# A hybrid decoder step on eight cores: row scatters and read back on other queues, four more gate jobs beside the recursion

**Trace summary.** The page is one execution under the profiler, slowest core; times in us unless marked ns, Lnnn a source line. Parts: engine busy times, 40 slices in busy tenths (PEclk is TensorE's granted clock), DMA queues, the critical chain, the costliest instruction groups (busy, mean ns, idle before and its releaser), DMA issues.

```text
span 562.1 us, 10322 instructions; the slowest of 8 cores (547.6 to 562.1 us)
## 1 busy us (share of the span) xinstructions
PE 510.8 (91%) x4351; PEld 482.0 (86%) x4351; DVE 253.3 (45%) x563; ACT 191.5 (34%) x446; POOL 67.0 (12%) x47
## 2 busy tenths in 40 slices
PE   1999999999998999783999999888989999999995
PEld 0778999999997989673778888768989999999995
DVE  2898558787877971014357634223051211110002
ACT  5823563565352131233365433226102211100001
POOL 0105033434430010120111111000000000000000
PEclk9999999999999999897899989977999999999998
DMA  8961128112145028959810002203999888878861
GB/s 215 285 138 41 36 45 221 39 38 58 38 131 153 36 68 154 297 136 208 263 38 2 2 11 97 83 20 98 281 334 352 285 296 293 294 266 283 285 213 38
DMA packets 42985, 86.76 MB, mean 154 GB/s; under 512 B 17868, under 2 KB 23932, under 8 KB 42748
## 3 DMA queue, kind: packets, MB, share of 16 engines
q1 hardware_dynamic: 38584, 80.26, 47.3%
q10 hardware_dynamic: 4356, 5.85, 4.0%
HBM read 81.13 MB, written 6.40 MB: 156 GB/s over the span
## 4 chain that ended last, share of the span: by engine, by line
PE 73%; DMA 13%; DVE 6%; ACT 4%; SPq 2%; POOL 1%; issue 1%; DVEq 0%; ACTq 0%; POOLq 0%
PE dense L894 27%; PE dense L887 21%; DMA wR<-in_wbig 9%; PE dense L877 6%; PE work L894 3%; DMA wR_late<-in_wbig 2%; PE dense L1024 2%; PE dense L1019 1%; PE dense L1013 1%; PE work L913 1%; DMA rc<-rows_r 1%; DVE wL L828 1%; ACT wH L820 1%; SPq L740 1%; POOL wL L824 1%
## 5 line engine op out<-in xcount | busy, mean ns | idle before, releaser
L887 PE MATMUL dense<-hH,wH 128*128 128x342 f32 (+3 forms) x288 | 93.3, 324 | 1.5 <-POOL wL L824 1.5
L887 PE MATMUL dense<-hL,wH 128*128 128x342 f32 (+3 forms) x288 | 91.7, 318 | 0.0
L887 PE MATMUL dense<-hH,wL 128*128 128x342 f32 (+3 forms) x288 | 91.6, 318 | 0.0
L887 PEld LDWEIGHTS dense<-hH,wH 128*128 128x128 f32 x288 | 54.8, 190 | 3.1 <-issue 2.2
L887 PEld LDWEIGHTS dense<-hL,wH 128*128 128x128 f32 x288 | 54.7, 190 | 0.2
L887 PEld LDWEIGHTS dense<-hH,wL 128*128 128x128 f32 x288 | 54.7, 190 | 0.0
L824 POOL TENSOR_TENSOR wL<-wR,wH 128x1024 fp32r<-128x1024 f32 x14 | 33.6, 2401 | 135.2 <-ACT wH L820 135.2
L1696 DVE SCALAR_TENSOR_TENSOR cv<-raw,cw_sb,cv 128x1031 f32<-128x1031 f32 x24 | 41.8, 1742 | 15.0 <-ACT cv L1239 14.5
L877 PE MATMUL dense<-wH,hH 128*128 128x256 f32 (+1 forms) x144 | 41.3, 287 | 7.0 <-DVE wL L828 7.0
L894 PE MATMUL dense<-hown,wR 128*128 128x132 f32 (+1 forms) x352 | 43.9, 286 | 0.9 <-DMA wR<-in_wbig 0.5
L894 PEld LDWEIGHTS dense<-hown,wR 128*128 128x128 f32 x352 | 42.7, 198 | 1.8 <-ACT gT L1210 1.4
(11 more groups left out here) (304 smaller groups left out, 907.3 us busy)
## 6 DMA issues: line engine op xcount, KB each, us to landing
wR<-in_wbig SPq DMA_DIRECT2D x86, 512.0 KB, 4.9
wR_late<-in_wbig SPq DMA_DIRECT2D x36, 512.0 KB, 4.9
rows<-in_x SPq DMA_DIRECT2D x4, 684.0 KB, 15.3
growb<-grow_d ACTq DMA_DIRECT2D x1, 1536.0 KB, 12.3
wR_late<-in_wbr SPq DMA_DIRECT2D x4, 384.0 KB, 7.4
wR<-in_wbr SPq DMA_DIRECT2D x4, 384.0 KB, 9.1
rows<-in_x SPq DMA_DIRECT2D x2, 688.0 KB, 7.3
out_win<-in_cw SPq DMA_DIRECT2D x2, 512.0 KB
```

The costliest lines, as they stand in the source:

```text
L887: ins = PE.matmul(bank[0:m, 0:hi - lo], x, y[:, k, lo:hi], start=(k == 0 and t == 0), stop=(k == KD - 1 and t == len(terms) - 1))
```

**Starting point.**

| | us |
|---|---|
| median of 3 runs (lowest, highest) | 564.97 (563.81, 588.36) |
| the profiled execution | 564.0 |
| its span, slowest core (1) | 562.1 |
| spans of cores 0 to 7 | 550.6, 562.1, 547.6, 558.4, 560.6, 550.0, 559.4, 549.7 |
| mean granted TensorE clock, lowest and highest core | 0.967, 0.978 |
| TensorE busy on core 1 | 510.8 (91%) |
| VectorE, ScalarE, GpSimd busy | 253.3, 191.5, 67.0 |
| chain that ended last | TensorE 73%, DMA 13%, VectorE 6%, ScalarE 4% |
| ScalarE's idle time ahead of the first value eviction after the blocks | 12.65 |
| one job of an own-token tile (16 recorded matmuls) | 1.80 |

**Task.**

```python
h = rms_norm(x, norm1)
proj = h @ w_in                      # q/k/v, z, a, b, q_b/k_b/v_b, gate_a, gate_b
# branch A: causal conv + SiLU on q/k/v, chunked gated delta rule with state S
a_mat = where(strict, einsum(kb, k) * decay, 0)
wu = triangular_solve(eye + a_mat, rhs)          # the inverse, then the recursion over chunks
v_new = u_c - w_c @ S; o_c = qg_c @ S + qk_c @ v_new; S = S * gl_c + kd_c.T @ v_new
o_a = rms_norm(o_a, gnorm_a) * silu(z)
# branch B: three groups, (window, dilation) = (128,1), (512,4), (2048,16)
o_b = sum_g weight_g * softmax(q k^T * scale + bias) v
merged = sigmoid(gate_a) * (o_a @ w_br_a) + sigmoid(gate_b) * (o_b @ w_br_b)
x = x + merged @ w_out
x = x + square(relu(rms_norm(x, norm2) @ w_up)) @ w_down
y = rms_norm(x, final_norm)
```

**Patch.** The row scatters (`rows_t`, `rows_r`) are issued by ScalarE after the last block step, no longer by SyncE. The third group's values are read back at the first `av` job of the second group, those of the second group after the last `av` job as before. The own keys and values, and the bias, cache and state loads, stand later in SyncE's order of tiles. Twelve jobs (4 z, 8 gates) are `EARLY`: the first eight in `work[2]` as before, the further four in `dense[0]` and `dense[1]`, once the attention steps are out of the order; two more gate jobs come in those banks behind the squares of the output.

```diff
-FILLERS = 8
+BESIDE, FILLERS = 8, 12
 EARLY = range(job_no("z", 0), job_no("z", 0) + FILLERS)
-JOB_BANK = [6 if n in EARLY else {"q": n % 2, "z": 2 + n % 2, "gate": 2 + n % 2}.get(job[0], n % 4) for n, job in enumerate(JOBS)]
+JOB_BANK = [6 if n in EARLY[:BESIDE] else {"q": n % 2, "z": 2 + n % 2, "gate": n % 2 if n < EARLY.stop + 2 else n % 4}.get(job[0], n % 4) for n, job in enumerate(JOBS)]
...
         if inverses and inverses[0] == ("qk", LASTU):
             before = len(order)
-            run_to(EARLY.stop)
+            run_to(EARLY[BESIDE])
...
-        if not queries_left and todo[at[0]][0] in EARLY:
+        if not queries_left and todo[at[0]][0] in (EARLY if not attention else EARLY[:BESIDE]):
             heads_of.append((todo[at[0]][1], EARLY_LATE, None))
...
     order.append(("osq",))
     after_osq = len(order)
+    if not attention:
+        run_to(max(EARLY.stop, todo[at[0]][0] + 2))
...
-            elif step < 4:
-
-                made, to, of = (("tv_made", rows_t, tv), ("rv_made", rows_r, blk_a))[step - 2]
-                sp.wait_ge(sem(made), 1)
-                for b in range(NB):
-                    sp.dma_start(to[b].rearrange("i n j -> n i j"), of[NUH * b:NUH * b + NUH].rearrange("n (i j) -> n i j", j=BLK)).then_inc(sem("rv_out"), 16)
...
-            steps_at = {AQV: (-1,), AQV + 2: (0, 1), AQV + 8: (2, 3), AQV + 11: (4,)}
+            steps_at = {AQV: (-1,), AQV + 2: (0, 1), AQV + 11: (4,)}
...
-            wait_emptied(sp, job_no("av", 2, True))
-            wait_emptied(sp, job_no("ak", 5, True))
-            for g in range(3):
-                (k_own and v_own)
             for w in range(Q0 + RAW, OUT):
                 load_tile(sp, w)
-                if w == Q0 + RAW + 1:
+                if w == Q0 + RAW + 6:
+                    wait_emptied(sp, job_no("av", 2, True))
+                    wait_emptied(sp, job_no("ak", 5, True))
+                    for g in range(3):
+                        (k_own and v_own, as before)
+                if w == Q0 + RAW + 4:
                     for dst, name in ((bias_s, "bias_s"), (kc, "kc"), (vc, "vc")):
...
-            if p == 0 and j == EARLY.stop:
+            if p == 0 and j == EARLY[BESIDE]:
+
+                pe.wait_ge(sem("pts_made"), 2)
+            if p == 0 and j == EARLY.stop + 2:
 
                 pe.wait_ge(sem("s_made"), NU)
                 pe.wait_ge(sem("o_out"), 2)
...
-                    wait_emptied(pe, EARLY[-1])
+                    wait_emptied(pe, EARLY[BESIDE - 1])
...
-            elif kind == "av" and j == job_no("av", 2, True):
-                act.wait_ge(sem("v_out"), 32)
-                for g, n in ((2, SMPU), (1, NCL)):
+            elif kind == "av" and j in (job_no("av", 1), job_no("av", 2, True)):
+                act.wait_ge(sem("v_out"), 16 * i)
+                for g, n in ((2, SMPU),) if i == 1 else ((1, NCL),):
...
+        def scatter_rows(act):
+            for made, to, of in (("tv_made", rows_t, tv), ("rv_made", rows_r, blk_a)):
+                act.wait_ge(sem(made), 1)
+                for b in range(NB):
+                    act.dma_start(to[b].rearrange("i n j -> n i j"), of[NUH * b:NUH * b + NUH].rearrange("n (i j) -> n i j", j=BLK)).then_inc(sem("rv_out"), 16)
...
+                elif ev == ("block", SUB + 8):
+                    scatter_rows(act)
```

More of the change, by code:

```diff
@@ L305, in ops @@
         if kind == "part":
-            before = [("S", SMPU), ("kd", SMPU)] if ev[2] == 0 and u == EARLY.stop else []
+            before = []
             if ev[2] == 0 and u in EARLY[1:]:
-                before = [("empty", u - 1)]
+                before = [("empty", u - 1 if u in EARLY[:BESIDE] else u - 2)]
             return [("pe", OWN * 4 / 2.4, before, ev)]
@@ L775, in program_sync @@
             sp.dma_start(dist[:], a["dist"]).then_inc(sem("dist_in"), 16)
-            wait_emptied(sp, job_no("av", 2, True))
-            wait_emptied(sp, job_no("ak", 5, True))
-            for g in range(3):
[L780 to L787, removed]
             for w in range(Q0 + RAW, OUT):
                 load_tile(sp, w)
-                if w == Q0 + RAW + 1:
+                if w == Q0 + RAW + 6:
+                    wait_emptied(sp, job_no("av", 2, True))
+                    wait_emptied(sp, job_no("ak", 5, True))
+                    for g in range(3):
+                        own = (KEY0[g] + NKEY[g]) // P - 1
+                        sp.dma_start(o["k_own"][g], kT[g][:, :, NKEY[g] - P:NKEY[g] + TSEQ]).then_inc(sem("out_done"), 16)
+                        if g == 2:
+                            sp.wait_ge(sem("v_out"), 32)
+                            sp.dma_start(o["v_own"][g, 0:P], v_d[g][PRE:TP]).then_inc(sem("out_done"), 16)
+                        else:
+                            sp.dma_start(o["v_own"][g, 0:P], vA[:, own]).then_inc(sem("out_done"), 16)
+                        sp.dma_start(o["v_own"][g, P:OWN], vS[:, g]).then_inc(sem("out_done"), 16)
+                if w == Q0 + RAW + 4:
                     for dst, name in ((bias_s, "bias_s"), (kc, "kc"), (vc, "vc")):
```

**Estimate beforehand.** The prediction took the slow cores (1, 3, 4, 6), where TensorE waits for weight tiles, to set the time. Its terms 4 + 1 + 6 + 5 - 1 = 15 us off gave 550 us, range 541 to 560.

**Effect.** Run time went down by 2.5%.

| | before | after |
|---|---|---|
| median (lowest, highest), us | 564.39 (561.92, 588.36) | 549.67 (548.44, 550.83) |
| ratio, 95% interval | | 0.9753 [0.9711, 0.9796] |
| span of the profiled execution, slowest core | 562.1 (core 1) | 546.5 (core 2) |
| spans of cores 0 to 7 | 550.6, 562.1, 547.6, 558.4, 560.6, 550.0, 559.4, 549.7 | 544.7, 546.3, 546.5, 541.3, 541.5, 545.3, 545.1, 541.1 |
| TensorE busy on that core | 510.8 (91%) | 507.0 (93%) |

One run of the kernel before, 588.36 us, fell in a slower state of the chip and is not in the ratio. By the ratio the kernel is 14 us faster, and its cores lie within 5.4 us of each other where they lay 14.5 us apart.

What follows compares the result with a forecast made beforehand.

Steps and rivals of the forecast that it cites:

- the scatters: Slow cores' value tiles: with row scatters on ScalarE's queue they start some 7 us earlier, ScalarE's idle holds the issues; 4 us off.
- the clock behind them: After the gap at the value tiles on the slow cores: 1 us off for the lower clock that followed it.
- the gates: Between the last unit's inverse and the output sum: four more gate jobs fill idle TensorE, 5 of their 7.2 us off.
- 1 us given back: Later weight tiles stream at a pace close to TensorE's, so 1 us is added back.
- the z tile: First z tile on slow cores: issued some 4 us sooner into emptier queues, 6 us of the 7.0 us wait off.
- The strongest way to slower: ScalarE's issues delay splits and evictions, read back slows last value tiles: TensorE loses about 8 us, z gains vanish, some 573 us.
- the earlier read back: Ahead of the first z tile: second group's values read back 20 us earlier, counted within the z tile's 6 us.
- The other cores: Cores without such a tile wait (547.6 to 550.6 us) gain little but the fillers and stay under the slow ones.

**Why the time was as predicted, and which terms were not.**

The time, 549.67 us, was forecast as 550, but that it came so close is in part luck: the sum of 15 us came from terms that were off in both directions. Two parts forecast at 5 us (the scatters and the clock behind them) gave no clear gain, and two parts forecast at 10 (the gates, with 1 us given back, and the z tile) gave some 14.

The main cause of the outcome is two changes of about equal worth. Four more gate jobs before the output sum, with one more that came with them, took the kernel alone to 556.08 us against 564.17 (ratio 0.9873 [0.9834, 0.9913], 7.2 us). The own keys and values taken out of the way of the first z tile took it alone to 556.63 us against 565.22 (0.9856 [0.9823, 0.9889], 8.1 us), and together with the later bias, cache and state loads to 555.32 against 564.17 (0.9874 [0.9832, 0.9916], 7.1 us). The early read back alone (0.9990 [0.9968, 1.0011]) and the scatters on ScalarE alone (0.9985 [0.9963, 1.0006]) measured no clear gain. The product of the gate ratio and the ratio of outputs with loads, 0.9873 x 0.9874 = 0.9749, is the whole change's 0.9753 within its interval [0.9711, 0.9796].

- **The scatters (4 us, and 1 us of clock: wrong).** The step said that with the scatters off SyncE the value tiles start 7 us sooner and that ScalarE's 12.7 us of idle time hold the issues. With the scatters alone moved, the three tiles behind them in SyncE's order did start 13 us sooner (204.94 against 218.19). The tile that TensorE had waited for is the next one. It stands behind a load that waits for the scatters themselves, and it started 3.5 us later (224.67 against 221.19); it was in time all the same, as it took 4.5 us and not 9.9. And the idle time did not hold the issues: evictions that TensorE needs fell due while ScalarE still issued, as eight scatters took it 11.6 us, against 7.2 on SyncE. TensorE then waited 4.4 us for evictions of ScalarE, where its longest wait had been 4.1 for the tile. In the whole change both waits were there, 2.0 us for the eviction and 3.2 for the tile. There the 1 MB of read back was issued just ahead of that tile, which took 9.75 us again, and the clock in the stretch of the last value tiles stayed at 0.91, that of core 1 before. The strongest way to slower named this very mechanism, issues ahead of evictions; it cost as much as the move gained, not 8 us more. The Trainium skill, "DMA: Bandwidth & Descriptors", section "Rules for kernel authors", says that spreading transfers over several issuing engines brings no bandwidth and saves only the sequencer's issue time; this trace agrees in that the time saved on SyncE came back on ScalarE.
- **The first z tile (6 us: right mechanism, a little small).** The step gave SyncE's order of issue, and emptier queues, as the cause, and they were: moving nine outputs from ahead of the first z tile to behind seven tiles, and nothing else, took the stretch from the last value eviction to the first z matmul from 20.4 to 22.8 us on the four late cores to 14.0 to 16.1 on all. On core 1 the tile was issued 4.7 us sooner and flew 10.4 us, not 14.3. The same step counted the earlier read back (of the third group's values; the prediction calls it the second's) as help. Read back early and alone, the 1 MB did shorten the z tile's flight, from 8.6 to 14.3 us to 6.9 to 9.5 over the cores. But it lengthened that of the last value tile that TensorE waits for from 7.2 to 10.2 us to 11.0 to 13.4, and put the last eviction 5.0 us later in the mean, for 2.8 us gained afterwards. The same page of the Trainium skill, section "Queues, rings and completion order", says that each DMA engine takes turns among its queues packet by packet; the longer tile load beside a read back on ScalarE's queue agrees.
- **The gates (5 us, less 1 us for the weight stream: too small, 7.2 measured, and by another way).** The forecast was idle time filled: four jobs, 5 of their 7.2 us. Five jobs moved, 9.0 us at the full clock. The stretch to the output sum had 5.4 us of idle TensorE and kept 0.8, so 4.6 us were absorbed; but 1.7 us went back, as part of the added matmuls ran at the lower clock, and the stretch grew by 6.1 us. That leaves 2.9 us. The larger part, 4.5 us, came from behind the output sum: that part is 180.9 us on core 1 before and 167.4 on core 2 after, 13.5 less, of which the five jobs are 9.0. Before, the granted clock was 0.50 from 373.5 to 387 us, past the output sum at 381.2; after, only from 372.0 to 378.8, and the sum comes at 379.1. So the four sum matmuls took 2.13 us before and 1.05 after, and the first 32 gate matmuls behind them 5.50 us, where the full clock gives 3.60: some 3.0 us in all. The waits for tiles in that part fell from 2.3 us to 0.9, another 1.4; nothing had to be given back to the weight stream. Together 2.9 + 4.5 make 7.4 us, and 7.2 was measured.
- **The other cores (half right).** The cores without the long wait for the z tile were to gain little but the gates and to stay under the others. They had 547.6 to 550.6 us, and the four shortest after have 541.1 to 544.7, so they did gain about the gates. But they did not stay under: core 2, one of them in the profiled run, is now the slowest. In the mean over the cores the last value eviction comes 3.4 us later than before (244.3 against 240.9). With the early read back alone it came 5.0 us later, with the scatters alone 0.4, so the read back is the likely cause; the kernel with only the two useful parts was not run.

**What to carry to other kernels.**

Look at what stands ahead of a weight tile in its queue: outputs that nobody waits for belong behind the tiles that TensorE will need next. Work put into idle time can earn more behind the gap than in it, by the clock; count both. Before a transfer is moved to an engine that seems idle, ask what its next instruction releases, as issues block that engine for as long as they take. And a large background transfer that is moved earlier has to be priced where it lands, not only where it leaves; here it made one tile late to make another early.

**What the runs showed of the hardware.**

The same eight scatters of 128 KB took SyncE 7.2 us to issue (2.85 and 4.30) and ScalarE 11.6 us (7.28 and 4.29). The difference is one issue, from the view of that line in the kernel with the scatters alone moved, core 3 (duration ns: lowest, median, highest):

```profile
L1290 ACTq DMA_DIRECT2D rows_t<-tv x4: 338/730/5390, 210.2 to 216.9; - x4
```

One of four took 5.39 us against a median of 0.73; on SyncE (core 1 before) the longest had been 1.67. It was issued some 5 us after a 1 MB write of values on the same queue and beside three weight tiles on the other. Whether the write ahead of it or the tiles held it up was not tried.

The granted clock fell from full to 0.50 near the end of the recursion in both kernels, and idle time alone does not explain it. Windows before, core 1, and after, core 2 (length; busy PE, PEld, DVE, ACT, POOL; clock; DMA share; GB/s):

```profile
366.00:374.00 8.00, 6.18 (x63) 4.68 (x62) 2.73 (x11) 3.64 (x12) 0.00 (x0) 0.97 0.10 36
373.80:387.00 13.20, 10.87 (x43) 10.02 (x43) 1.12 (x4) 6.58 (x9) 0.00 (x0) 0.50 0.06 21
...
362.00:372.00 10.00, 10.00 (x89) 8.45 (x85) 1.61 (x7) 3.44 (x13) 0.00 (x0) 1.00 0.39 133
372.20:378.40 6.20, 6.20 (x28) 6.15 (x29) 1.12 (x4) 2.40 (x4) 0.00 (x0) 0.50 0.31 99
```

Before, TensorE had no wait over 0.8 us from 360 us to the fall at 373.5. After, the profile shows it busy without a break for the 10 us ahead of the fall at 372.0, while matmuls of 4 columns of the last unit alternated with gate matmuls. Which of these instructions matters was not tried. The clock came back at 378.8 in the kernel after, where gate matmuls had followed one another from 373.61 on, and at 387 in the kernel before, where such a run of gates began only at 383.15.
